# Down projection of two feed-forward layers: one 512-column matmul for both halves of the activation, a row evicted at its end

## The diff under test

The halves of the activation lie side by side in one tile `act_both`. For each weight tile `row_half` issues one 512-column matmul with the high weights (both halves, into columns 0 to 255 and 256 to 511 of a bank) and one 256-column matmul with the low weights into columns 0 to 255. Both lines of a row add up in the same bank, bank m % 4. DVE waits for the second line of the row, adds the bank's two halves to `h` with two operations, and then makes the low weights of two units, by both `lo_after` calls.

```diff
--- before.py
+++ after.py
@@ -390,7 +390,7 @@
         LINE_READ[(f"ffn{_f}", "gate", _n)] = ("act_raw", FT * _f + _n + 1)
         LINE_READ[(f"ffn{_f}", "up", _n)] = ("act_up", FT * _f + _n + 1)
     for _m in range(KT):
-        LINE_READ[(f"ffn{_f}", "down", _m, 0)] = ("down_used", KT * _f + _m + 1)
+        LINE_READ[(f"ffn{_f}", "down", _m, 0)] = ("h_ready", H_BATCH[f"ffn{_f}"] + _m + 1)
         LINE_READ[(f"ffn{_f}", "down", _m, 1)] = ("h_ready", H_BATCH[f"ffn{_f}"] + _m + 1)
 _m = "mixer"
 LINE_READ[(_m, "low")] = ("low_ready", 1)
@@ -442,7 +442,9 @@
             _i = int(_k[0] == "ffn0")
             _last[2] = ("pair_gated", KT * (_i + 1))
             _last[3] = ("normal", 2 * KT * (_i + 1))
-    if _k[0] in ("ffn0", "ffn1", "embed"):
+    if _k[1] == "down":
+        LINE_BANK.append(_k[2] % 4)
+    elif _k[0] in ("ffn0", "ffn1", "embed"):
         LINE_BANK.append(_g % 4)
     elif _k[1:] in (("qa", 0), ("qa", 1)):
 
@@ -455,7 +457,8 @@
         LINE_BANK.append(2 + RESULT[("mixer", "rel")] % 2)
     else:
         LINE_BANK.append(_g % 2)
-    LINE_BEFORE.append(_last.get(LINE_BANK[-1]))
+
+    LINE_BEFORE.append(None if _k[1] == "down" and _k[3] else _last.get(LINE_BANK[-1]))
     _last[LINE_BANK[-1]] = LINE_READ[_k]
 
 
@@ -676,8 +679,8 @@
     p_lo = a2.sb("p_lo", [2, SEQ], F32R)
     pp = wide[:, :, 0:SEQ]
     a3 = Alloc(nc)
-    act_hi = a3.sb("act_hi", [FT, SEQ], F32R)
-    act_lo = a3.sb("act_lo", [FT, SEQ], F32R)
+    act_both = a3.sb("act_both", [FT, 2, SEQ], F32R)
+    act_hi, act_lo = act_both[:, :, 0], act_both[:, :, 1]
     a3.close()
     a3 = Alloc(nc)
     gg_hi, gg_lo = y_hi[:, :, 0:SEQ], y_lo[:, :, 0:SEQ]
@@ -1773,15 +1776,16 @@
                 finish(j)
             rest_of_act(FT - 1)
             for m in range(KT):
-
-                dve.scalar_tensor_tensor(h[:, m, 0:SEQ], line_wait((name, "down", m, 0))[:, 0:SEQ], 0.25,
-                                         h[:, m, 0:SEQ], ALU.mult, ALU.add).then_inc(down_used, 1)
-                lo_after(name, "down", m, 0)
+                bank = line_wait((name, "down", m, 1))
+                dve.scalar_tensor_tensor(h[:, m, 0:SEQ], bank[:, 0:SEQ], 0.25, h[:, m, 0:SEQ], ALU.mult,
+                                         ALU.add).then_inc(down_used, 1)
                 if m:
                     rest_of_h(("mixer", "embed")[f], m - 1, SEQ)
                 dve.wait_ge(down_used, KT * f + m + 1)
-                dve.scalar_tensor_tensor(h[:, m, 0:SEQ], line_wait((name, "down", m, 1))[:, 0:SEQ], 0.25,
-                                         h[:, m, 0:SEQ], ALU.mult, ALU.add).then_inc(h_ready, 1)
+                dve.scalar_tensor_tensor(h[:, m, 0:SEQ], bank[:, SEQ:2 * SEQ], 0.25, h[:, m, 0:SEQ], ALU.mult,
+                                         ALU.add).then_inc(h_ready, 1)
+                if m < KT - 1:
+                    lo_after(name, "down", m, 0)
                 if m < KT - 1:
                     lo_after(name, "down", m, 1)
             one_piece()
@@ -2146,6 +2150,21 @@
                 for m, (stay, move) in enumerate(here):
                     ins = pe.matmul(bank[:, 0:n], stay, move[:, first + k, 0:n], start=(k, m) == (0, 0),
                                     stop=(k, m) == (depth - 1, 2))
+            ins.then_inc(line_done, 1)
+
+        def row_half(f, m, half):
+
+
+            key = (f"ffn{f}", "down", m, half)
+            hi, lo = unit(key)
+            bank = line_open(key)
+            for k in range(FT // 2):
+                at = half * FT // 2 + k
+                if m == 0:
+                    pe.wait_ge(act_ready, FT * f + at + 1)
+                pe.matmul(bank[:, 0:2 * SEQ].rearrange("p (a t) -> p a t", a=2), hi[:, k], act_both[:, at],
+                          start=at == 0, stop=False)
+                ins = pe.matmul(bank[:, 0:SEQ], lo[:, k], act_hi[:, at], start=False, stop=at == FT - 1)
             ins.then_inc(line_done, 1)
 
         def two_lines(keys, n, src, depth, first, at, ready):
@@ -2405,9 +2424,7 @@
                     two_norm_sums()
             for m in range(KT):
                 for half in range(2):
-                    first = half * FT // 2
-                    line((name, "down", m, half), SEQ, (act_hi, act_lo), FT // 2, first, 0,
-                         ready=(lambda k: pe.wait_ge(act_ready, FT * f + first + k + 1)) if m == 0 else None)
+                    row_half(f, m, half)
 
         ffn(0)
 
```

## The computation

```python
def swiglu(x, w_in, w_out):
    gate, up = jnp.split(x @ w_in, 2, axis=-1)
    return (jax.nn.silu(gate) * up) @ w_out

def second_block(x, p, ffn1_norm, ffn1_w_in, ffn1_w_out, mix_norm, mix_w_in, ...):
    h = x
    for i in range(DEPTH_2):                      # DEPTH_2 = 1, SEQ = 256, D_MODEL = 1024, D_FF = 2816
        h = h + 0.5 * swiglu(rms_norm_2(h, ffn1_norm[i]), ffn1_w_in[i], ffn1_w_out[i])
        h = h + hybrid_mixer(rms_norm_2(h, mix_norm[i]), ...)
        h = h + 0.5 * swiglu(rms_norm_2(h, ffn2_norm[i]), ffn2_w_in[i], ffn2_w_out[i])
...
```

## Baseline

| | before |
|---|---|
| median of 3 runs | 1159.62 us (1159.59 to 1159.91) |
| span of the profiled execution | 1158.5 us |
| PE busy | 1118.8 us, 97% |
| PE weight loads busy | 1096.5 us, 95% |
| DVE busy | 826.3 us, 71% |
| ACT busy | 628.0 us, 54% |
| POOL busy | 256.3 us, 22% |
| chain that ended last, by engine | PE 79%, DVE 13%, ACT 4% |
| chain, line L2147 on PE (`line` and `result` banks) | 49% and 18% |

### Profiler output for the unedited kernel

The page is one execution under the profiler, slowest core; times in us unless marked ns, Lnnn a source line. Parts: engine busy times, 40 slices in busy tenths (PEclk is TensorE's granted clock), DMA queues, the critical chain, the costliest instruction groups (busy, mean ns, idle before and its releaser), DMA issues.

```text
span 1158.5 us, 23093 instructions
## 1 busy us (share of the span) xinstructions
PE 1118.8 (97%) x9108; PEld 1096.5 (95%) x9108; DVE 826.3 (71%) x1843; ACT 628.0 (54%) x1164; POOL 256.3 (22%) x214
## 2 busy tenths in 40 slices
PE   6999999999999999999999999989999999999996
PEld 6999999999999999999999999978999999999995
DVE  7964356879544687888766799577857877777666
ACT  6555545564655547544444653584455654444464
POOL 1056553200656614000000008300770000000000
PEclk9999999999999999999999999999999999999998
DMA  6454333354433434555455453225453555544551
GB/s 244 154 182 146 110 120 105 128 178 154 184 132 124 154 116 167 216 189 184 163 194 190 180 203 127 110 76 173 175 168 139 191 182 182 182 171 176 180 203 37
DMA packets 38635, 185.05 MB, mean 160 GB/s; under 512 B 12536, under 2 KB 14840, under 8 KB 19968
## 3 DMA queue, kind: packets, MB, share of 16 engines
q1 hardware_dynamic: 38528, 183.57, 45.2%
HBM read 182.49 MB, written 1.06 MB: 158 GB/s over the span
## 4 chain that ended last, share of the span: by engine, by line
PE 79%; DVE 13%; ACT 4%; issue 2%; DMA 1%; DVEq 0%; POOL 0%; SPq 0%; ACTq 0%
PE line L2147 49%; PE result L2147 18%; DVE w_lo L1343 4%; PE line L2460 2%; PE turn L2304 1%; PE result L2338 1%; PE score L2281 1%; PE score L2479 1%; PE stat L2338 1%; PE score L2285 1%; ACT w_hi L876 1%; ACT w_hi L875 1%; DVE root L1378 1%; DVE rstd L1365 1%; PE score L2147 1%
## 5 line engine op out<-in xcount | busy, mean ns | idle before, releaser
L852 POOL TENSOR_TENSOR w_lo<-raw,w_hi 128x512 fp32r<-128x512 f32 x168 | 224.2, 1366 | 545.7 <-ACT w_hi L875 545.6
L1343 DVE TENSOR_TENSOR w_lo<-raw,w_hi 128x512 fp32r<-128x512 f32 (+2 forms) x544 | 338.2, 666 | 3.0 <-ACT w_hi L910 2.0
L2147 PE MATMUL line<-x_hi,w_hi 128*128 128x256 f32 (+1 forms) x1048 | 309.1, 295 | 16.0 <-DVE x_lo L1399 9.3
L2147 PE MATMUL line<-x_hi,w_lo 128*128 128x256 f32 (+1 forms) x1048 | 299.1, 285 | 0.0
L2147 PE MATMUL line<-x_lo,w_hi 128*128 128x256 f32 (+1 forms) x1048 | 298.8, 285 | 0.0
L875 ACT ACTIVATE w_hi<-raw 128x1024 fp32r<-128x1024 f32 (+1 forms) x177 | 179.5, 1014 | 91.1 <-PE line L2147 36.5
L2147 PEld LDWEIGHTS line<-x_hi,w_hi 128*128 128x128 f32 x1048 | 199.4, 190 | 22.7 <-issue 13.5
L2147 PEld LDWEIGHTS line<-x_lo,w_hi 128*128 128x128 f32 x1048 | 199.1, 190 | 0.9
L2147 PEld LDWEIGHTS line<-x_hi,w_lo 128*128 128x128 f32 x1048 | 199.6, 190 | 0.0
L2147 PE MATMUL line<-y_hi,w_hi 128*128 128x256 f32 (+1 forms) x656 | 192.6, 294 | 1.0 <-DVE y_lo L1407 0.3
L2147 PE MATMUL line<-y_hi,w_lo 128*128 128x256 f32 (+1 forms) x656 | 185.4, 283 | 0.0
(11 more groups left out here) (376 smaller groups left out, 2354.0 us busy)
## 6 DMA issues: line engine op xcount, KB each, us to landing
raw<-in_weights SPq DMA_DIRECT2D x145, 1024.0 KB, 4.8
raw<-in_weights SPq DMA_DIRECT2D x32, 704.0 KB, 4.1
rel_raw<-in_rpb SPq DMA_DIRECT2D x64, 24.0 KB, 4.8
h<-in_tokens SPq DMA_DIRECT2D x2, 544.0 KB, 6.4
raw<-in_weights SPq DMA_DIRECT2D x2, 512.0 KB, 6.3
rbias<-bias_by_distance SPq DMA_DIRECT2D x8, 128.0 KB, 4.9
out<-wide SPq DMA_DIRECT2D x4, 256.0 KB, 2.5
consts<-in_consts SPq DMA_DIRECT2D x1, 960.0 KB, 7.1
```

Of the source, the lines that this page charges most:

```text
L852: pool.tensor_tensor(w_lo[:, u % CUT, at], raw[:, u % RAW, at], w_hi[:, u % CUT, at].bitcast(F32), ALU.subtract).then_inc(lo_pool, 1)
L1343: dve.tensor_tensor(w_lo[:, u % CUT, at], raw[:, u % RAW, at], w_hi[:, u % CUT, at].bitcast(F32), ALU.subtract).then_inc(lo_cut, 1)
L2147: ins = pe.matmul(bank[:, 0:n], stay, move[:, first + k, 0:n], start=(k, m) == (0, 0), stop=(k, m) == (depth - 1, 2))
```

## Expected

PE was taken to set the pace in the down rows: 1159.6 - 3 (saved starts) + 50 (row-boundary waits) + 7 (stage ends) = 1213.6 us. Predicted 1214 us, range 1204 to 1233.

## Measured

Run time went up by 6.3%.

| | before | after |
|---|---|---|
| median | 1159.61 us (1157.61 to 1161.87, 6 runs) | 1231.99 us (1228.84 to 1237.49, 6 runs) |
| ratio of after to before | | 1.0632, 95% interval 1.0619 to 1.0645 |
| span of the profiled execution | 1158.5 us | 1235.7 us |
| PE busy | 97% | 93% |
| mean granted clock of PE | 0.995 | 0.971 |

The change costs 72 us.

What follows compares the result with a forecast made beforehand.

Steps and rivals of the forecast that it cites:

- The waits, forecast at 50 us: Down-row boundaries: PE idles 3.7 us (2.9 after row 0) for the next unit's low weights; 25.1 us a stage, 50 for two.
- The ends of the stages, forecast at 7 us: After row 7 of each down stage, the next stage's first unit comes late: 4 us and 3 us.
- The matmuls, forecast to save 3 us: Down rows: 44 matmuls instead of 66 save the fixed cost of 22 starts and weight swaps, 0.2 us a row.
- The clock, named as a risk and left out of the sum: Down rows: if gaps bring PE's clock to half speed at some rows, their columns take twice as long; 1225 or 1240 us.
- the likeliest case: Whole kernel: the summed forecast of 1213.6 us, given as 1214 us, without a fall of the clock; chance of slower 0.95.
- The end of the kernel before: Sign for the clock risk: after PE had done nearly nothing, the granted clock fell to a mean of 0.82.
- the clock's branch: Down rows: the case in which gaps bring PE's clock to half speed at some rows; time 1225 or 1240 us.
- The way to the other side: Row boundaries: low pieces ready in time, PE never waits, only saved starts remain, 1156.5 us; chance of faster 0.03.

## Afterwards

### Why the prediction was right: the low weights left the time in which they were hidden

**The main cause.** DVE used to make the low weights of the next row's first unit in the middle of a row, while PE worked on the second half. The change puts that call behind the end of the row, so PE, which sets the pace, waits at each of 14 row boundaries for DVE: in the trace after the change the waits are 45.0 us in sum, 3.3 us each as a rule. With only that call put back and all else of the change kept, the kernel took 1162.2 us; with only DVE's order changed in the kernel before, and its matmuls and banks untouched, it took 1237.8 us. The kernel before takes 1159.6 and the changed one 1232.0 us.

**The waits, forecast at 50 us: right. The ends of the stages, forecast at 7 us: a little too much.** The forecast took the durations of the work that would now follow one another (handover, addition, x_lo, square, addition, four pieces of low weights) and got 3.7 us a boundary. The trace after has 3.59 us between the two matmuls, 3.47 beyond the usual 0.12. With the clock held up inside the stages by thrown-away matmuls in the gaps, and the next row still waiting for its low weights, the matmuls of the two stages took 47.5 us longer than before in the trace, from first to last, where the forecast had 50 for the waits less 3 for saved starts. The gaps at the ends of the stages cost 3.8 and 1.4 us there, where it had estimated 4 and 3. That this kernel as a whole took 1215.0 us, close to the 1214 of the forecast, is partly luck: some 3.5 us of it are matmuls at the lower clock behind the ends of the stages, which the sum did not have.

**The matmuls, forecast to save 3 us: too much.** The step that failed is that a start and a swap of weights cost something in a dense stream, estimated at 0.2 us a row; no run shows that. A tile with one 512-column and one 256-column matmul takes 0.353 us, three of 256 columns 0.355. Rows with the change's matmuls and the old place of the low weights took 7.77 us, before 7.81. Taking out 22 of 66 matmuls of a row is worth 0.04 us, under 2 ns for each; the time is in the columns, and those stayed. The Trainium skill, in "TensorE: Matmul & The Clock Gate", section "Wait — 56ns, not 53.3ns?", gives a fixed cost of about 2.5 ns for each back-to-back matmul at the high clock. The 1.8 ns for each that the rows give here are of that size.

**The clock, named as a risk and left out of the sum: it came true, and is 17 of the 18 us by which the likeliest case was too low.** The forecast was 1214 us, with 1225 or 1240 if the clock fell at some rows; 1232 us came. The granted clock went from 1.00 to 0.5 behind most waits, so the first part of the next row ran at 1.2 GHz: a tile took 0.64 us there in place of 0.353. In the profiled execution, the slowest of six, 12 of 14 rows were begun so. Beside the same rows of a kernel in which PE was kept busy in the waits with thrown-away matmuls, each took 1.4 to 2.7 us longer, 22.0 us in sum. That this is the clock and not something else in the waits is shown by that kernel: its rows started no earlier after the row before, the clock stayed at 1.00 inside the stages, and 17 us were gone from the median. The end of the kernel before, where a nearly idle PE had a mean clock of 0.82, was a sign of it; it should have been a term and not a branch. The Trainium skill tells of this under "HAM oscillation — how this bites in real kernels" on the same page: in a loop whose every round waits for longer than it computes, each round starts at the half clock, and pays for that beside the wait. The trace agrees for 12 of 14 rounds, though a round's work (7.8 us) is longer here than its wait (2.7 to 3.3 us).

**The range of 1204 to 1233 us held by 1 us, and that is partly luck.** Its upper part took in a piece of the clock's branch, 1225 or 1240 us, for which no working stands. The six runs of the changed kernel go with their mean granted clock, from 1228.8 us at 0.980 to 1236.5 and 1237.5 us at 0.970 and 0.971, and these last two lie beyond the range.

**The way to the other side, low weights ready in time and 1156.5 us for the saved starts alone:** with the low weights put back the kernel took 1162.2 us, which is no gain but 2.7 us of loss against 1159.5 for the kernel before in the same runs (ratio 1.0024, 1.0013 to 1.0034). Even without the waits this change had next to nothing to win, since the matmuls it takes out are worth 0.6 us in all. Of the 2.7 us, 1.0 us is seen in the trace at the end of the second stage, where both additions of the last row come after its end; the rest stays open.

### What to carry to other kernels

When evictions of a stage are merged or delayed, look at what else the evicting engine did between them: work that feeds the next step must keep its place in the stretch that hides it, or it lands on the critical path with the whole queue ahead of it. In a dense stream of matmuls count columns and not instructions: with the same columns, fewer and wider matmuls saved 0.04 us in 7.8. And a new wait of TensorE has a second price, the lower clock behind it; here it was 17 us at least, beside some 53 us of waits at the row boundaries and the ends of the stages.

### What the runs showed of the hardware that was not expected

The clock fell behind waits of 1.92 us too, at 3 of 14 boundaries in the kernel that made the low weights ahead of the additions, and behind 12 of 14 in the changed kernel, where most were 3.3 us. With the short waits the boundaries that were hit differed between the two stages. Behind the other two it stayed up. The times of the changed kernel spread over 8.7 us from run to run, those of the kernel before over 4.8 us in the 16 runs beside the experiments. In both the faster runs are by and large those with the higher mean granted clock (0.980 and 0.970 at the two ends of the changed kernel, 0.997 and 0.992 of the kernel before); what decides in a run how often the clock falls was not tested.
